# Expert weights fetched in pairs of units with 8 KB per partition, and a tail ordered by token block

## The chip, the core and the metric

The kernel runs on one core of a Trainium2 chip. The metric is the device time of one execution in microseconds (us), as the median of several runs. TensorE is called PE, VectorE DVE, ScalarE ACT, GpSimd POOL and SyncE SP; PEld is PE's loading of stationary weights. 0.2% of the time is 2.4 us.

## What is computed

One layer of an encoder trunk on 256 tokens of 2048 features, all in float32. After a mixer (projections, a long convolution, a spatial gate; not touched by the change) comes a mixture of experts, and one final RMSNorm:

```
h = rms_norm(x, g_ffn)
# top-1 of 4 expert groups, then top-2 of the 4 experts in it: comb[token, expert]
act = silu(h @ w_gate[e]) * (h @ w_up[e])        # 16 experts, w_gate, w_up: (2048, 512)
x  += sum over e of (act * comb[:, e]) @ w_down[e]   # w_down: (512, 2048)
out = rms_norm(x, g_final)
```

## The kernel before

**Units.** All weights pass through SBUF in units of 256 x 512 or 128 x 1024 numbers, 512 KB each: SP starts the transfer into a place of `raw` or `raw_more` (sixteen places in the expert part, `slot_m`), ACT rounds the unit to float32r (`w_hi`, line 487), DVE subtracts that from the unit (`w_lo`, line 896), and PE multiplies both with the tokens and adds in PSUM. The split parts live in a ring of six (`ring`). Semaphores count: `ld[place]` what has landed, `hi_done`, `lo_done` and `unit_done` what ACT, DVE and PE have finished. A place is free again when DVE has split its unit, so SP's `load_m` waits for `lo_done`, always in the order of the units.

**Groups.** The expert part runs over four expert groups (`GROUPS`), in the order that the routing gives, with 96 units each: gate and up of expert 0 (16 units), then for each further expert gate, up (16) and the rows of `w_down` of the expert before (8), and at the end 8 units of `w_down` of the last expert. So 64 units of a group are gate or up. Each group gathers its tokens into 128 slots. In groups of kind 3 (the first and third, p = 0 and 2) a unit takes six matmuls; in groups of kind 2 (p = 1 and 3), where at most 64 slots are used, high and low part of the tokens stand side by side and a unit takes four. In those, eight units (5, 13, 21, 29, 45, 53, 69, 77; `NATIVE`, "whole units") aren't split at all: PE reads them as float32 straight from their place (line 1982), and the place is free when PE is done (`unit_done`).

**Which rows a unit holds.** In group 0 partition p of a unit has rows p and 128 + p of its 256, as two pieces of 2 KB. In groups 1 to 3 it has rows 2p and 2p + 1, one piece of 4 KB. The gathered tokens must stand in the same order; the matmuls of `gather_all` (line 1949) do that by taking every second feature (`c::UK`) as stationary operand. They run during group 0, for eight regions r of 256 features, at units `STORE_AT` = 38 + 5r; ACT and DVE split the tokens of a region ahead of that (`tokens_hi`, `tokens_lo`) into four alternating buffers that are parts of `y_hi` and `y_lo`.

**Order of the work.** Each engine's order is written out by hand: ACT, DVE and PE each walk over the 96 units and run small jobs ("hooks") after given units, among them: `perm_evac` (ACT, after unit 19 in group 0 and 26 in the others), the copy or the fold of the last expert's activations (`act_split_hi` after 87; in kind 2 `silu_folded` after 86 and `act_first_half` after 87, with `product_folded` and `act_second_half` on DVE), for which PE transposes after unit 85 (kind 3) or sums after 81 (kind 2).

**Tail.** After the last unit of the last group y is split (`y_evac`), PE scatters it to the tokens in eight parts (`scatter_own`), DVE adds each into `x2_tok` (`scatter_add`, line 1421), ACT sums squares (`square`, line 749), DVE and POOL make the reciprocal root (`rstd`), DVE and ACT scale and multiply with `g_final`, and SP stores four parts of 512 KB (line 444). There are two blocks of 128 tokens (b) and four pieces of 512 features (q). The order of the parts is s = 2q + b, so both blocks are complete only at the end, and one `rstd` serves both blocks.

The final store waits for its data alone:

```
for b in range(TB):
    for c, done in ((0, "y_out_act"), (1, "y_out_dve")):
        cols = slice(c * W, (c + 1) * W)
        sp.wait_ge(S[done], 2 * b + 2)
        sp.dma_start(out[0, b * P:(b + 1) * P, cols], wide_t[:, b, cols])
```

Of the kernel before, what the change touches and what calls it, by code (L numbers as in the profile page):

```python
# [33 lines left out]
P = 128  # L34
L = 256
# [16 lines left out]
UK = 2  # L52
RAW, SPLIT = 8, 4
# [38 lines left out]
def paired_rows(k):  # L92

    u, j = k // UK, k % UK
    return slice(u * UK * P + j, (u + 1) * UK * P, UK)

# [19 lines left out]
def build(nc, x, w_in, w_hy_out, w_sg_out, w_out, w_gate, w_up, w_down, b_in, filt_w3, hy_skip,  # L116
# [4 lines left out]
    with ctx:  # L121
# [178 lines left out]
        tok_hi = [y_hi[:, n * N:(n + 1) * N].rearrange("p (b f) -> p b f", b=TB) for n in range(4)]  # L300
        tok_lo = [y_lo[:, n * N:(n + 1) * N].rearrange("p (b f) -> p b f", b=TB) for n in range(4)]
# [11 lines left out]
        def _(sp):  # L313
# [7 lines left out]
            def load_m(i8, p, u, src):  # L321
# [5 lines left out]
                if u < RAW:  # L327

                    sp.wait_ge(lo_done, 8 * M8 - RAW + u + 1)
                elif u == RAW:  # L330

                    sp.wait_ge(unit_done, 8 * M8)
                s = u % RAW_M
                sp.dma_start(slot_m(u), src).then_inc(ld[s], 16)
# [54 lines left out]
            def expert(i8, p, pos, e, kinds):  # L389

                for kind in kinds:
                    if kind in "gu":
                        w = (w_gate if kind == "g" else w_up)[0]
                        for u in range(8):
                            block_ = w[bass.ds(e, 1), u * UK * P:(u + 1) * UK * P, :]
                            if 0 < p < GROUPS:
                                src = block_.rearrange("e (p j) n -> p (e j) n", j=UK)
                            else:
                                src = block_.rearrange("e (j p) n -> p (e j) n", p=P)
                            load_m(i8, p, pos, src)  # L400
                            pos += 1
# [64 lines left out]
        def _(act):  # L466
# [14 lines left out]
            def splits_m(i8, i, p, lo_, hi_, hooks={}):  # L481

                for u in range(lo_, hi_):
                    if u not in whole_units(p):
                        act.wait_ge(ld[u % RAW_M], loaded_m(i, u))
# [254 lines left out]
            def square(n, m):  # L740

                b = m % 2
                qs = slice(0, 2) if m < 2 else slice(1 + m // 2, 2 + m // 2)
                act.wait_ge(S["sc_add"], 8 * n + (m + 3))
                before_it = m if m <= 2 else m - 1
                if before_it or not static_le(n, GROUPS - 1):
                    act.wait_ge(S["sumsq3"], 6 * n - 6 * (GROUPS - 1) + before_it)
                junk = bank[:, 4:6] if m < 2 else bank[:, 4 + b:5 + b]
                nc.scalar.activation(junk.rearrange("p q n -> p (q n)"), x2_tok[:, b, qs.start * N:qs.stop * N],
                                     ACT.Square, accum_out=stat[:, 56 + 3 * b + m // 2:57 + 3 * b + m // 2]  # L750
                                     ).then_inc(S["sumsq3"], 1)

            def group(i8, i, p, first, last):
# [56 lines left out]
                if kind == 2:  # L810
                    hooks = {13: [lambda: gate_evac(0)], 19 if first else 26: [perm_evac]}
# [3 lines left out]
                    hooks[86] = [lambda: silu_folded(PER - 1)]  # L815
                    hooks[87] = [lambda: act_first_half(PER - 1)]
# [1401 lines left out]
```

## Time and profile before

| | |
|---|---|
| median of 3 runs | 1215.12 us (1214.18 to 1215.28) |
| profiled execution, whole | 1217.16 us |
| its span | 1214.8 us |
| PE, DVE, ACT busy | 98%, 77%, 60% of the span |
| granted PE clock, mean | 0.994 |
| bytes read from HBM | 326 MB |

The span runs from the first to the last instruction that the profile shows. The expert part begins near 680 us: ACT turns to the units of group 1 near 820 us, of group 2 near 937 and of group 3 near 1075, and to its last unit near 1193; then comes the tail. A window's DMA share is the mean busy share of the sixteen DMA engines; it can read up to 1.04, since a packet is booked where it begins.

### The profile page before, as it was taken

Reading aid. Unit: us, or ns where it says so; the run is one execution under the profiler, and the core shown is the slowest. Engines: PE = TensorE matmul, PEld = TensorE weight load, DVE = VectorE, ACT = ScalarE, POOL = GpSimd, SP = SyncE. Lnnn points to the kernel's source line nnn. Section 1 sums busy time; section 2 is a strip of 40 time slices with the busy share of each in tenths; the row PEclk is TensorE's granted clock in tenths of the full one; section 3 lists DMA queues with packets and bytes.
Section 4 is the critical chain, followed back from the end, with each engine's and each line's share of the span. In section 5 each row is a group of like instructions: output and inputs, shape, how many; then the busy total and the mean of one; then the engine's idle time right before and its main releaser. Section 6 shows DMA issues by size and latency. Waiting matters only on the chain.

```text
span 1214.8 us, 15603 instructions
## 1 busy us (share of the span) xinstructions
PE 1187.9 (98%) x5334; PEld 937.2 (77%) x5334; DVE 933.3 (77%) x1063; ACT 727.3 (60%) x835; POOL 8.1 (1%) x12
## 2 busy tenths in 40 slices
PE   9999999999999999999999999999999999999995
PEld 7788888768778688888888888886667788876763
DVE  5657766667868775555554899879999999889987
ACT  5654455443243344444444688777888788787885
POOL 0000000000000000000000000000000000000001
PEclk9999999999999999999999999999999999999998
DMA  9586655655455466666554899989999999999994
GB/s 348 183 303 176 201 172 179 200 170 156 135 161 167 135 198 199 194 227 241 197 166 129 323 378 385 328 295 362 403 409 401 409 409 409 402 338 396 409 406 153
DMA packets 133404, 329.52 MB, mean 271 GB/s; under 512 B 11500, under 2 KB 12749, under 8 KB 132818
## 3 DMA queue, kind: packets, MB, share of 16 engines
q1 hardware_dynamic: 128112, 319.86, 74.0%
q10 hardware_dynamic: 5218, 8.74, 2.1%
q8 instruction: 39, 0.64, 0.2%
q14 instruction: 35, 0.29, 0.1%
HBM read 326.46 MB, written 2.10 MB: 270 GB/s over the span
## 4 chain that ended last, share of the span: by engine, by line
PE 84%; DVE 10%; DMA 3%; ACT 2%; issue 1%; SPq 1%; ACTq 0%; DVEq 0%
PE bank L1594 15%; PE bank L1595 15%; PE bank L1601 15%; PE bank L1993 7%; PE bank L1988 7%; DVE w_lo L896 5%; PE bank L1990 5%; PE bank L2063 2%; PE bank L2058 2%; PE bank L1727 2%; PE bank L2060 2%; PE bank L1982 2%; DVE w_more L896 1%; DMA raw_more<-in_w_up 1%; DVE w_lo_last L896 1%; PE bank L1745 1%
## 5 line engine op out<-in xcount | busy, mean ns | idle before, releaser
L885 DVE TENSOR_TENSOR w_lo<-raw,w_hi 128x1024 fp32r<-128x1024 f32 x212 | 257.1, 1222 | 179.1 <-ACT w_hi L473 177.1
L473 ACT ACTIVATE w_hi<-raw 128x1024 fp32r<-128x1024 f32 x212 | 223.5, 1059 | 256.9 <-PE bank L1601 256.6
L1594 PE MATMUL bank<-w_hi,feat_hi 128*128 128x512 f32 x632 | 253.7, 401 | 1.5 <-ACT w_hi L473 1.5
L1595 PE MATMUL bank<-w_hi,feat_lo 128*128 128x512 f32 x632 | 246.3, 390 | 0.0
L1601 PE MATMUL bank<-w_lo,feat_hi 128*128 128x512 f32 x632 | 169.2, 389 | 0.0
L896 DVE TENSOR_TENSOR w_lo<-raw_more,w_hi 128x1024 fp32r<-128x1024 f32 x125 | 149.0, 1219 | 10.0 <-ACT w_hi L487 8.1
L896 DVE TENSOR_TENSOR w_lo<-raw,w_hi 128x1024 fp32r<-128x1024 f32 x117 | 139.2, 1218 | 6.1 <-ACT w_hi L487 4.2
L1594 PEld LDWEIGHTS bank<-w_hi,feat_hi 128*128 128x128 f32 x632 | 118.8, 188 | 29.0 <-issue 3.6
L487 ACT ACTIVATE w_hi<-raw_more 128x1024 fp32r<-128x1024 f32 x125 | 128.9, 1054 | 17.7 <-PE bank L1993 9.4
L1595 PEld LDWEIGHTS bank<-w_hi,feat_lo 128*128 128x128 f32 x632 | 118.7, 188 | 26.5 <-issue 2.9
L1601 PEld LDWEIGHTS bank<-w_lo,feat_hi 128*128 128x128 f32 x632 | 118.6, 188 | 25.1
L487 ACT ACTIVATE w_hi<-raw 128x1024 fp32r<-128x1024 f32 x117 | 121.5, 1056 | 24.6 <-PE bank L1993 15.5
L1988 PE MATMUL bank<-w_hi,mid_hi 128*128 128x512 f32 x232 | 80.8, 400 | 0.0
L1993 PE MATMUL bank<-w_lo,mid_hi 128*128 128x512 f32 x232 | 74.0, 400 | 2.2 <-DVE w_lo L896 2.1
L1993 PEld LDWEIGHTS bank<-w_lo,mid_hi 128*128 128x128 f32 x232 | 42.1, 188 | 17.4 <-DVE w_lo L896 9.1
L1988 PEld LDWEIGHTS bank<-w_hi,mid_hi 128*128 128x128 f32 x232 | 42.5, 188 | 14.8 <-ACT w_hi L487 3.2
L2058 PE MATMUL bank<-w_hi,act_hi 128*128 128x512 f32 x136 | 48.6, 396 | 0.0
L1594 PE MATMUL bank<-w_hi,mid_hi 128*128 128x512 f32 x120 | 47.0, 391 | 0.0
L1595 PE MATMUL bank<-w_hi,mid_lo 128*128 128x512 f32 x120 | 46.7, 389 | 0.0
L2063 PE MATMUL bank<-w_lo,act_hi 128*128 128x512 f32 x136 | 42.3, 392 | 0.0
L896 DVE TENSOR_TENSOR w_more<-raw,w_more 128x1024 fp32r<-128x1024 f32 x32 | 39.0, 1219 | 2.6 <-ACT w_more L487 2.2
L896 DVE TENSOR_TENSOR w_lo_last<-raw,w_hi_last 128x1024 fp32r<-128x1024 f32 x31 | 37.8, 1219 | 1.3 <-ACT w_hi_last L487 0.9
(337 smaller groups left out, 1871.1 us busy)
## 6 DMA issues: line engine op xcount, KB each, us to landing
raw<-in_w_in SPq DMA_DIRECT2D x144, 512.0 KB, 4.4
raw<-in_w_gate SPq DMA_DIRECT2D x96, 512.0 KB, 8.2
raw_more<-in_w_up SPq DMA_DIRECT2D x96, 512.0 KB, 8.3
raw<-in_w_down SPq DMA_DIRECT2D x64, 512.0 KB, 10.0
raw_more<-in_w_down SPq DMA_DIRECT2D x64, 512.0 KB, 11.4
raw<-in_w_out SPq DMA_DIRECT2D x32, 512.0 KB, 4.2
raw_more<-in_w_gate SPq DMA_DIRECT2D x32, 512.0 KB, 9.4
raw<-in_w_up SPq DMA_DIRECT2D x32, 512.0 KB, 11.3
```

The source lines that it names most:

```text
L473: nc.scalar.activation(w_hi[:, u % SPLIT], raw[:, u % RAW], ACT.Copy).then_inc(hi_done, 1)
L487: nc.scalar.activation(ring(p, u)[0], slot_m(u), ACT.Copy).then_inc(hi_done, 1)
L885: V.tensor_tensor(w_lo[:, u % SPLIT], slot(u), w_hi[:, u % SPLIT], ALU.subtract).then_inc(lo_done, 1)
L896: V.tensor_tensor(to_lo, slot_m(u), to_hi, ALU.subtract).then_inc(lo_done, 1)
L1594: mm(acc[b], hi[:, k, cols], w_hi[:, s, j], start=first and j == 0, stop=False)
L1595: mm(acc[b], lo[:, k, cols], w_hi[:, s, j], start=False, stop=False)
L1601: last = mm(acc[b], hi[:, k, cols], w_lo[:, s, j], start=False, stop=final and j == UK - 1)
L1988: mm(bank[:, dst], hi[:, k], from_hi[:, j], start=opens and j == 0, stop=False)
L1990: mm(bank[:, dst], lo[:, k], from_hi[:, j], start=False, stop=False)
L1993: last = mm(bank[:, dst], hi[:, k], from_lo[:, j], start=False, stop=closes and j == UK - 1)
L2058: mm(bank[:, dst + j], hi, from_hi[:, j], start=start, stop=False)
L2063: last = mm(bank[:, dst + j], hi, from_lo[:, j], start=False, stop=False)
```

## The change

Four edits come together.

1. In groups 1 to 3 the gate and up weights are fetched two units at a time (`load_pair`): rows 4p to 4p + 3 of 512 go to partition p, one piece of 8 KB, into two neighbouring places. One transfer of 1 MB counts on the semaphore of the even unit alone; ACT (and PE for whole units) wait for it at both units (`loaded_with`, and `loaded_m` counts what the odd place's semaphore is short of). SP waits for both places to be free first. `w_down` and group 0 stay as they are.
2. For the new order of the rows the gather takes every fourth feature; the split tokens lie in two buffers of 512 features instead of four of 256, `tokens_hi` and `tokens_lo` run five units earlier, and PE waits for both halves of a region of 512.
3. Hooks move: `perm_evac` from 19 to 21 and from 26 to 28, the fold or copy of the last expert from 86 and 87 to 87 and 88.
4. In the tail the parts of block 0 come first (t = 4b + q), each into its own bank; four squares of 1024 columns replace two of 1024 and four of 512; variance, `rstd` and output are made block by block.

```diff
+NEAR = 2 * UK
+def in_pair(p, u):
+    return 0 < p < GROUPS and any(0 <= u - at < 16 for at in GATE_AT)
...
         def loaded_m(i, u):
             before_m = M8 if u % RAW_M < RAW else 0
-            return 16 * (96 // RAW_M) * i + 16 * (before_m + u // RAW_M + 1)
+            return 16 * (96 // RAW_M) * i + 16 * (before_m + u // RAW_M + 1 - with_neighbour(i, u))
+        def loaded_with(p, u):
+            return u - u % 2 if in_pair(p + u // 96, u % 96) else u
...
-        tok_hi = [y_hi[:, n * N:(n + 1) * N].rearrange("p (b f) -> p b f", b=TB) for n in range(4)]
+        tok_hi = [y_hi[:, n * W:(n + 1) * W].rearrange("p (b f) -> p b f", b=TB) for n in range(2)]
...
+            def load_pair(i8, p, u, src):
+                place_free(i8, p, u)
+                place_free(i8, p, u + 1)
                 s = u % RAW_M
-                sp.dma_start(slot_m(u), src).then_inc(ld[s], 16)
+                dst = raw[:, s:s + 2] if s < RAW else raw_more[:, s - RAW:s - RAW + 2]
+                sp.dma_start(dst.rearrange("p t j n -> p (t j) n"), src).then_inc(ld[s], 16)
...
-                            if 0 < p < GROUPS:
-                                src = block_.rearrange("e (p j) n -> p (e j) n", j=UK)
+                        if 0 < p < GROUPS:
+                            for u in range(0, 8, 2):
+                                load_pair(i8, p, pos, w[bass.ds(e, 1), u * UK * P:(u + 2) * UK * P, :].rearrange(
+                                    "e (p j) n -> p (e j) n", j=NEAR))
+                                pos += 2
...
             for n, (k, cols) in enumerate(((0, slice(0, TB)), (1, slice(0, TB)), (2, slice(0, 1)), (2, slice(1, 2)),
-                                           (3, slice(0, TB)))):
+                                           (3, slice(0, 1)), (3, slice(1, 2)))):
                 if n == 4:
                     pool.wait_ge(S["gl_in"], 16)
-                    pool.wait_ge(S["sc_add"], 8 * (GROUPS - 1) + 2)
                     for b in range(TB):
+                        pool.wait_ge(S["sc_add"], 8 * (GROUPS - 1) + 4 * b + 1)
...
                 if r >= 4:
-                    act.wait_ge(S["ga_all"], r - 3)
-                nc.scalar.activation(tok_hi[r % 4], wide_t[:, :, r * L:(r + 1) * L], ACT.Copy
+                    act.wait_ge(S["ga_all"], 2 * (r // 2) - 2)
+                nc.scalar.activation(tok_hi[r // 2 % 2][:, :, r % 2 * L:(r % 2 + 1) * L], wide_t[:, :, r * L:(r + 1) * L], ACT.Copy
...
-                b = m % 2
-                qs = slice(0, 2) if m < 2 else slice(1 + m // 2, 2 + m // 2)
-                act.wait_ge(S["sc_add"], 8 * n + (m + 3))
+                b, h = m // 2, m % 2
+                act.wait_ge(S["sc_add"], 8 * n + 2 * m + 2)
...
-                    hooks = {13: [lambda: silu(0)], 19 if first else 26: [perm_evac]}
+                    hooks = {13: [lambda: silu(0)], 21 if first else 28: [perm_evac]}
-                    hooks[87] = [lambda: act_split_hi(PER - 1)]
+                    hooks[88] = [lambda: act_split_hi(PER - 1)]
...
-                        hooks.setdefault(STORE_AT[r] - 1, []).append(lambda r=r: tokens_hi(r))
+                        hooks.setdefault(STORE_AT[r] - 6, []).append(lambda r=r: tokens_hi(r))
...
-            act.wait_ge(S["rstd_ready"], 5)
             for b in range(TB):
+                act.wait_ge(S["rstd_ready"], 5 + b)
...
+            def add_own(n, t):
+                b, q = t // 4, t % 4
+                dve.wait_ge(S["sc_mm"], 8 * n + t + 1)
+                dst = x2_tok[:, b, q * N:(q + 1) * N]
+                V.tensor_tensor(dst, bank[:, q], dst, ALU.add).then_inc(S["sc_add"], 1)
...
-            dve.wait_ge(S["sumsq3"], 6)
-            link(V.tensor_reduce(stat[:, 20:22], stat[:, 56:62].rearrange("p (b q) -> p b q", b=TB), AX, ALU.add))
-            mean_square(3, stat[:, 20:22])
+            def block_norm(b):
+                dve.wait_ge(S["sumsq3"], 2 * b + 2)
+                link(V.tensor_tensor(stat[:, 20 + b:21 + b], stat[:, 56 + 2 * b:57 + 2 * b],
+                                     stat[:, 57 + 2 * b:58 + 2 * b], ALU.add))
+                V.tensor_scalar(var[:, 3, b:b + 1], stat[:, 20 + b:21 + b], 1.0 / D, EPS, ALU.mult, ALU.add
+                                ).then_inc(S["var_ready"], 1)
+            block_norm(0)
             scaled(2)
             scaled(3)
-            dve.wait_ge(S["rstd_ready"], 5)
+            block_norm(1)
             for b in range(TB):
+                dve.wait_ge(S["rstd_ready"], 5 + b)
...
-                pe.wait_ge(S["tok_lo"], r + 1)
+                pe.wait_ge(S["tok_lo"], r - r % 2 + 2)
...
-                            last = mm(bank[:, 3, c * 2 * CAP:(c + 1) * 2 * CAP], half[:, b, c::UK], perm_all[:, b],
+                            last = mm(bank[:, 3, c * 2 * CAP:(c + 1) * 2 * CAP], half[:, b, UK * (r % 2) + c::NEAR], perm_all[:, b],
...
+                def scatter_own(t):
+                    b, q = t // 4, t % 4
+                    if b == 0:
+                        pe.wait_ge(S["yg_lo"], 4 * i + q + 1)
+                    else:
+                        pe.wait_ge(S["sc_add"], 8 * i + t - 3)
+                    scatter(2 * q + b, q)
```

## Rows read from the trace of the kernel before

**Rows 1.** The page: engines over the span, and a costly group.

```profile
PE 1187.9 (98%) x5334; PEld 937.2 (77%) x5334; DVE 933.3 (77%) x1063; ACT 727.3 (60%) x835; POOL 8.1 (1%) x12
...
L1988 PEld LDWEIGHTS bank<-w_hi,mid_hi 128*128 128x128 f32 x232 | 42.5, 188 | 14.8 <-ACT w_hi L487 3.2
```

**Rows 2.** Windows by stage: length, busy per engine, PE clock, DMA share, GB/s.

```profile
800.00:830.00 30.00, 28.94 (x128) 22.64 (x127) 25.19 (x29) 23.36 (x31) 0.00 (x0) 1.00 0.84 295
975.00:1005.00 30.00, 30.00 (x135) 24.59 (x134) 27.89 (x28) 24.16 (x28) 0.00 (x0) 1.00 1.03 409
1066.00:1096.00 30.00, 29.23 (x120) 21.55 (x119) 29.22 (x30) 26.55 (x31) 0.00 (x0) 1.00 0.91 336
1096.00:1126.00 30.00, 30.00 (x127) 20.87 (x126) 28.78 (x30) 23.13 (x28) 0.00 (x0) 1.00 1.02 397
1155.00:1170.00 15.00, 14.75 (x65) 9.93 (x64) 13.18 (x11) 11.35 (x12) 0.00 (x0) 1.00 1.03 409
```

**Rows 3.** Chain of work, 1125 to 1215 us: start, us, what.

```profile
1151.84 15.93 DMA raw_more<-in_w_up
...
1179.17 12.32 DMA raw_more<-in_w_down
```

**Rows 4.** The instructions of line 384.

```profile
L384 SPq DMA_DIRECT2D x_tok<-in_x x2: 354/389/424, 539.2 to 539.6; - x2
```

**Rows 5.** Windows in which the loads of line 384 flow.

```profile
543.00:544.00 1.00, 1.00 (x6) 0.84 (x5) 0.89 (x1) 0.00 (x0) 0.00 (x0) 1.00 0.97 406
544.00:545.00 1.00, 1.00 (x6) 0.81 (x5) 0.00 (x0) 0.71 (x1) 0.00 (x0) 1.00 0.96 393
```

**Rows 6.** Timeline of the SP queue, 1060 to 1215 us.

```profile
1068.72 9.16 SPq L334 DMA_DIRECT2D raw_more<-in_w_up  x8
...
1089.24 10.64 SPq L334 DMA_DIRECT2D raw_more<-in_w_up  x8
...
1147.39 10.27 SPq L334 DMA_DIRECT2D raw_more<-in_w_up  x8
```

**Rows 7.** The page, DMA issues: count, size, median us to landing.

```profile
raw<-in_w_gate SPq DMA_DIRECT2D x96, 512.0 KB, 8.2
```

**Rows 8.** Waits of the SP queue: us in total, times, longest.

```profile
SPq L334 <- PE bank L1982: 43.6, 13, 5.0
```

**Rows 9.** Waits in 1066 to 1192 us: total, times, longest.

```profile
DVE act_lo L1490 <- ACT act_hi L781: 4.2, 1, 4.2
```

**Rows 10.** Timeline of DVE, 1060 to 1070 us.

```profile
1067.47 2.36 DVE L896 TENSOR_TENSOR w_lo<-raw_more,w_hi 128x1024 fp32r<-128x1024 f32 x2 [0.25 <-ACT w_hi L487]
```

**Rows 11.** The instructions of line 1949: ns min/median/max.

```profile
L1949 PEld LDWEIGHTS bank<-perm_all,y_hi x32: 193/195/196, 736.5 to 792.8; 128*128 128x128 f32 x32
```

**Rows 12.** Timeline, 1184 to 1215 us.

```profile
1197.57 4.86 DVE L1421 TENSOR_TENSOR x_tok<-bank,x_tok 128x512 f32<-128x512 f32 x8
...
1199.48 1.03 ACT L749 ACTIVATE bank<-x_tok 128x1024 f32<-128x1024 f32 x1 [2.80 <-DVE x_tok L1421]
...
1200.44 0.19 ACT L749 ACTIVATION_READ_ACCUMULATOR bank<-x_tok 128x1 f32 x1
...
1204.61 0.16 DVE L1567 TENSOR_REDUCE stat<-stat 128x2 f32<-128x6 f32 x1 [2.17 <-ACT bank L749]
...
1204.88 1.28 DVE L1457 TENSOR_TENSOR wide<-x_tok,gl_row 128x512 f32<-128x512 f32 x2
1205.05 1.07 POOL L461 TENSOR_TENSOR rstd<-var,minus_half 128x2 f32<-128x2 f32 x1 [3.51 <-DVE var L902]
...
1206.48 0.72 ACT L870 ACTIVATE wide<-bias,rstd 128x512 f32<-128x512 f32 x1 [1.96 <-POOL rstd L461]
...
1207.84 2.90 SPq L444 DMA_DIRECT2D out<-wide  x4
```

**Rows 13.** Windows of the final store.

```profile
1209.00:1210.00 1.00, 0.00 (x0) 0.00 (x0) 0.00 (x0) 0.04 (x1) 0.00 (x0) 0.50 0.99 401
1213.00:1214.00 1.00, 0.00 (x0) 0.00 (x0) 0.00 (x0) 0.00 (x0) 0.00 (x0) 0.50 0.90 352
```

More of the change, by code:

```diff
@@ L260, in loaded_m, with with_neighbour @@
             before_m = M8 if u % RAW_M < RAW else 0
-            return 16 * (96 // RAW_M) * i + 16 * (before_m + u // RAW_M + 1)
+            return 16 * (96 // RAW_M) * i + 16 * (before_m + u // RAW_M + 1 - with_neighbour(i, u))
+        def with_neighbour(i, u):
+            if u % 2 == 0:
+                return 0
+            end = 96 * i + u if static_le(i, GROUPS - 1) else 96 * GROUPS - 1
+            return sum(1 for n in range(u % RAW_M, end + 1, RAW_M) if in_pair(n // 96, n % 96))
+        def loaded_with(p, u):
+            return u - u % 2 if in_pair(p + u // 96, u % 96) else u
         def comb_slot(n):
@@ L393, in expert @@
                         w = (w_gate if kind == "g" else w_up)[0]
-                        for u in range(8):
-                            block_ = w[bass.ds(e, 1), u * UK * P:(u + 1) * UK * P, :]
-                            if 0 < p < GROUPS:
-                                src = block_.rearrange("e (p j) n -> p (e j) n", j=UK)
[L398 to L401, printed above, removed]
+                        if 0 < p < GROUPS:
[4 more added lines that the diff above has]
+                        else:
+                            for u in range(8):
+                                load_m(i8, p, pos, w[bass.ds(e, 1), u * UK * P:(u + 1) * UK * P, :].rearrange(
+                                    "e (j p) n -> p (e j) n", p=P))
+                                pos += 1
                     elif kind == "r":
@@ L740, in square @@
             def square(n, m):
-                b = m % 2
-                qs = slice(0, 2) if m < 2 else slice(1 + m // 2, 2 + m // 2)
-                act.wait_ge(S["sc_add"], 8 * n + (m + 3))
[L745 to L751, printed above, removed]
+                b, h = m // 2, m % 2
+                act.wait_ge(S["sc_add"], 8 * n + 2 * m + 2)
+                if m >= 2 or not static_le(n, GROUPS - 1):
+                    act.wait_ge(S["sumsq3"], 4 * n - 4 * (GROUPS - 1) + m - 1)
+                nc.scalar.activation(bank[:, 4 + 2 * h:6 + 2 * h].rearrange("p q n -> p (q n)"),
+                                     x2_tok[:, b, h * W:(h + 1) * W], ACT.Square,
+                                     accum_out=stat[:, 56 + m:57 + m]).then_inc(S["sumsq3"], 1)
             def group(i8, i, p, first, last):
@@ L810, in group @@
                 if kind == 2:
-                    hooks = {13: [lambda: gate_evac(0)], 19 if first else 26: [perm_evac]}
+                    hooks = {13: [lambda: gate_evac(0)], 21 if first else 28: [perm_evac]}
                     for e in range(1, PER):
@@ L838, in group @@
                     y_evac_here(3)
-                    for m in range(6):
+                    for m in range(4):
                         square(i, m)
@@ L1396, in tokens_lo @@
                 dve.wait_ge(S["tok_hi"], r + 1)
-                V.tensor_tensor(tok_lo[r % 4], wide_t[:, :, r * L:(r + 1) * L], tok_hi[r % 4],
-                                ALU.subtract).then_inc(S["tok_lo"], 1)
+                half = slice(r % 2 * L, (r % 2 + 1) * L)
+                V.tensor_tensor(tok_lo[r // 2 % 2][:, :, half], wide_t[:, :, r * L:(r + 1) * L],
+                                tok_hi[r // 2 % 2][:, :, half], ALU.subtract).then_inc(S["tok_lo"], 1)
             def take_lo(n, q):
@@ L1526, in group @@
                         y_evac(i, q)
-                    for s in range(8):
-                        scatter_add(i, s, s % 4)
+                    for t in range(8):
+                        add_own(i, t)
                     return
@@ L2076, in scatter_last @@
                     scatter(s, 2 + s % 2)
[L2078 to L2084 removed]
+                def scatter_own(t):
+                    b, q = t // 4, t % 4
+                    if b == 0:
+                        pe.wait_ge(S["yg_lo"], 4 * i + q + 1)
+                    else:
+                        pe.wait_ge(S["sc_add"], 8 * i + t - 3)
+                    scatter(2 * q + b, q)
                 def perm_transpose():
@@ L2127, in group @@
                 if last:
-                    for q in range(4):
-                        scatter_own(q)
+                    for t in range(8):
+                        scatter_own(t)
             for g in range(GROUPS):
```

38 lines of the change are left out of this document (17 added, 21 removed).

## The prediction

> **What bounds the kernel now.** I read the head of the page first, then the windows by stage, then the chain of work that ended last over its final 90 us. The head shows TensorE (PE) busy for 98% of the span [rows 1], which says little, since overlapping matmuls count as busy also while their start is held back. The windows tell the stages apart [rows 2]. In the expert part (from about 680 us) three engines need nearly the same time for one unit of weights, that is one 512 KB transfer, one split by ScalarE (ACT) and VectorE (DVE), and four or six matmuls. In 975 to 1005 us (group 2, six matmuls a unit) PE is busy for 30.00 of 30 us and DVE for 27.89: PE leads there, and the DMA engines, also full (share 1.03 at 409 GB/s), are only filling the sixteen places ahead of it. In the last stretch (from 1066 us, the last units of group 2 and then group 3 with four matmuls a unit) DVE is busy for 29.22 of 30 us at first, with the DMA at 0.91 and 336 GB/s; from 1096 us on the DMA engines are full (1.02, later 1.03). The chain then says who ends it: 15.93 us of it lie in one transfer of `w_up` and 12.32 us in one of `w_down` [rows 3]. So the last group starts bound by DVE and PE and ends bound by the DMA, and after its last transfer, which lands near 1192 us, some 22 us of tail follow (scatter, squares, norm, store). The profiled execution took 1217.16 us for a span of 1214.8, so 2.4 us lie outside the span. It is 2.0 us above the median of 1215.12. I take differences from the span and subtract them from the median.
>
> **Part 1, runs of 8 KB.** In groups 1 to 3 the gate and up weights are 64 of 96 units; two units now come in one transfer, with 8 KB in one piece per partition where it was 4 KB. A unit at 4 KB costs 524288 B / 409 GB/s = 1.282 us [rows 2]. For 8 KB pieces there is a row too: the two 1 MB loads of `x` at L384 have 8 KB a partition and go out at 539.2 and 539.6 us [rows 4], and in two windows in which they flow the engines moved 406 and 393 GB/s at shares of 0.97 and 0.96 [rows 5], or 414 GB/s at full share; 4 KB pieces make 409/1.03 = 397. The ratio is 1.043 at most. Two windows of 1 us are coarse (packets are booked where they start), so between no gain and 0.043 I take 0.03: 0.04 us a unit. Below nothing: pieces of 8 KB that go slower than two of 4 KB. These windows speak against that, but x comes from another tensor, so I keep it as a rival.
>
> The price counts only where the DMA sets the end. Group 2 is led by PE, group 1 by DVE and PE, with ACT and DMA just keeping up; I take nothing from them. In the last group the issues show it: `w_up` of the second expert goes out from 1089.24 to 1099.88, and its last two units fall at the start of the full stretch; after them come four runs of 8 gate or up units, the last from 1147.39 on [rows 6]. That makes 34 units by 0.04 = **1.4 us**; bounds are 0 and, if all 56 issued after 1068.72 counted, 56 x 0.055 = 3.1 us.
>
> A rule of the Trainium skill speaks against this gain: "DMA: Bandwidth & Descriptors", section "Why small descriptors are slow (HBM only)", puts a fixed overhead of about 3 cycles on a packet that takes its bytes/32 cycles. By it 8 KB saves 3 of 262 cycles, 1.1% or 0.015 us a unit, and this term would be an estimated 0.5 us in place of 1.4.
>
> **What pairing costs.** A pair waits until both places are free, and both units are ready only when both have landed: up to one unit, 1.28 us, later for the first. What hides it on the way in is the queue: a gate unit lands 8.2 us after its issue in the median [rows 7], so six others are in flight. What hides it on the way out is that the last 16 units of every group are `w_down` and stay single; ACT and DVE work off a unit in about 1.14 us against 1.28 of transfer, and have caught up the one late unit before unit 95. Four of the 32 pairs of the last group hold a place that a whole unit used (5, 13, 29 and 53, read by PE at L1982, so 21, 29, 45 and 69 wait for PE); there SP waits for PE, 43.6 us in 13 waits over both groups, 5.0 the longest [rows 8]. Their first halves now wait too. Queued behind are only later loads. I cost it at 0; without the queue it is 1.28 us for each such pair. Fewer SP issues (half of 192) save nothing, since SP waits anyway.
>
> **Part 2, hooks moved by a unit or two.** At the end of group 2 ACT stops at the hook after unit 87 until PE has passed unit 85 and transposed; DVE idles for 4.2 us behind it [rows 9], and then runs back to back from 1067.47 [rows 10]. With the hook after unit 88 ACT splits one unit more in the stall. That is one unit of DVE, 1.14 us, at the end of groups 0 and 2. DVE isn't alone on the path, though: PE idles for only 1.06 us in 800 to 830 and 0.77 in 1066 to 1096 [rows 2], and PE's own work closes in once it waits less. Between 0 and 1.14 each I take 0.7, together **1.4 us**. At groups 1 and 3 the fold moves from 86 to 87 and its second half to 88; PE starts unit 88 at most 0.5 us later and waits for DVE's split there anyway: 0. `perm_evac` two units later shortens a stall of ACT that DVE's ring covers: 0. The tokens are split five units earlier in group 0, with one DVE operation still just ahead of each even gather, as now; PE leads there, and the gather's weight loads with a stride of 2 elements take 195 ns [rows 11] against 188 of the contiguous ones [rows 1]. A stride of 4 has no row; 7 ns more again for each of 64 loads would be 0.4 us, and I cost it at 0 and leave the 0.4 to the range.
>
> **Part 3, the tail.** All in [rows 12]. The eight adds run from 1197.57, 0.6 us each, last one done at 1202.5; the new order (block 0 first) leaves that as it is. Today two squares of 1024 columns (1.03 and 0.19 for the accumulator) and four of 512 keep DVE waiting until 1204.6. Four of 1024 columns need 1.24 each. Square 0 can start after the second add (1198.9), 1 after the fourth (1200.1), 2 after the sixth (1201.4), 3 after the eighth (1202.6), and ends at 1203.85. The norm of block 0 no longer waits for that: its add and scale start after the last DVE add at 1202.5, `var` is there at 1202.9, GpSimd's power of 1.07 us ends at 1204.0, and ACT begins block 0's output 0.36 us later (today 1206.12 to 1206.48), at 1204.4, just after it is free from squaring. Today it begins at 1206.48. The first store goes out 1.36 us after that (1207.84 today), so at 1205.8, **2.05 us** earlier. Block 1: DVE is in `scaled` until 1204.2 (1.28 us for two), `var` at 1204.6, power until 1205.7, ACT from 1206.1, output complete at 1207.5. That is early enough, because the store itself then sets the end: its 2.1 MB take 5.1 us at some 410 GB/s; a window in its middle has 401, and the one from 1213 on 352, so that the bytes end near 1213.9, 0.9 us before the end of the span, and began near 1208.8, 0.9 us after the first issue, without a gap [rows 13]; and the second megabyte is due only at 1209.3. So the end moves by the first issue: 2.05 us, between 1.2 (if block 0's norm is held up by the 0.6 us operations around it) and 2.4.
>
> **Sum.** 1.4 + 1.4 + 2.05 = 4.85 us: the profiled execution would take 1212.3, and the median 1215.12 - 4.85 = 1210.3 us, 0.4% faster. What a measurement can tell from no change is 0.2%, 2.4 us, so the bound lies at 1212.7.
>
> **Rivals.**
> (a) Only the tail pays. The two halves of a pair become ready together, which gives back what 8 KB saves, and PE takes over at both boundaries (its idle time is small, [rows 2]). Against it: PE does idle there, and the last units are single. 1215.1 - 2.05 = 1213.1, within 0.2%.
> (b) All of it pays: the DMA was holding back group 1 as well (ACT was near its landings), 120 units by 0.055 = 6.6, with 2.3 and 2.05: 10.9 us, 1204.2. Against it: DVE has 29.22 busy of 30 us.
> (c) The other side: the queue runs dry at pairs that wait for PE. Place: the pairs with units 21, 29, 45, 69 of groups 1 and 3. Price 1.28 us each where nothing else is in flight, eight pairs, 10.2 us: 1215.1 - 4.85 + 10.2 = 1220.5. It decides once four pairs lose all of it (the gain is gone), and is slower by 0.2% with six. For it: in 1066 to 1096 the DMA has a share of 0.91 and is not full. Against: 8.2 us in flight in the median [rows 7].
> (d) 8 KB pieces change nothing, the rest is as forecast: 1215.1 - 3.45 = 1211.7, inside the forecast's range. By the rule of the Trainium skill above ("DMA: Bandwidth & Descriptors") it would be an estimated 1211.2.
>
> **Chances.** The forecast with (d): 0.55; (a) 0.22; (b) 0.11; (c) 0.12. The forecast's own range is 1208.5 to 1212.3. The range for 8 in 10 takes in (a) and half the way to (b): 1207.0 to 1214.0. Faster by over 0.2%: 0.55 x 0.95 + 0.11 + a little of (a) = 0.67; within: the rest of (a), of the forecast and of a mild (c) = 0.22; slower: 0.11.
>
> **What the new profile would show.** Right: GB/s of about 420 in windows of the last group in which only gate and up weights flow, against 409; the DMA rows still in the chain at its end; the DVE wait for `act_hi` at the end of groups 0 and 2 shorter by 1.1 us; the last landing 2 to 3 us earlier; squares over before 1203.9 on today's clock, the first store 2 us ahead of today's place, and the store still gapless. Wrong: shares below 0.9 with SP waiting for PE after the pairs named in (c); a landing that comes early but a chain through DVE or PE instead; a gap between the stores of the two blocks, which would put the norm of block 1 on the path. What would make it wrong is above all that PE is nearer to the bound than its idle time says.

## The result: slower by 0.2%

The changed kernel takes **1218.98 us** in the median (7 runs, 1217.45 to 1219.75) beside 1216.52 us of the kernel before (7 runs on the same chip, 1214.18 to 1217.08). The ratio is **1.0021 (1.0011 to 1.0031)**, 2.5 us more. Forecast were 1210.3 us with a range of 1207.0 to 1214.0, so both the time and the sign were missed. Differences in us to the kernel before are worked out from the ratio, here and below; the difference of two medians can be up to 0.8 us away from it (7.0 beside 7.8 for e1_gather4). The profiled execution took 1219.11 us for a span of 1217.3, against 1217.16 and 1214.8.

**What the profile after shows.** The page first; its issue row answers to [rows 7].

```profile
PE 1193.1 (98%) x5334; PEld 943.5 (78%) x5334; DVE 933.3 (77%) x1065; ACT 726.4 (60%) x831; POOL 9.0 (1%) x13
...
raw<-in_w_gate SPq DMA_DIRECT2D x36, 1024.0 KB, 9.0
```

PE is busy 5.2 us longer and PEld 6.3 us longer than in [rows 1], with the same number of matmuls. The same matmuls have become dearer somewhere. The instructions of the gather's line (ns, min/median/max) say where:

```profile
L1986 PEld LDWEIGHTS bank<-perm_all,y_hi x32: 307/319/329, 736.5 to 798.9; 128*128 128x128 f32 x32
L1986 PE MATMUL bank<-perm_all,y_hi x32: 279/396/396, 736.7 to 799.0; 128*128 128x256 f32 x32
L1986 PEld LDWEIGHTS bank<-perm_all,y_lo x32: 329/329/332, 736.9 to 799.3; 128*128 128x128 f32 x32
```

A stationary load that took 195 ns [rows 11] now takes 319 to 329, and the matmul behind it is held back with it: 396 ns for 281 in the kernel before, whose line is the first of these. The other two are from the chain of 735 to 800 us, the eight matmuls of one gather before and after (start, us):

```profile
L1949 PE MATMUL bank<-perm_all,y_hi x32: 278/281/285, 736.7 to 792.9; 128*128 128x256 f32 x32
```

```profile
736.89 0.95 PE bank L1949 x8
```

```profile
736.84 1.75 PE bank L1986 x8
```

The windows by stage (columns as in [rows 2]):

```profile
800.00:830.00 30.00, 30.00 (x137) 24.64 (x136) 24.36 (x28) 22.99 (x28) 0.00 (x0) 1.00 0.81 297
975.00:1005.00 30.00, 30.00 (x135) 24.53 (x134) 28.68 (x29) 23.92 (x27) 0.00 (x0) 1.00 1.02 416
1066.00:1096.00 30.00, 30.00 (x129) 23.11 (x128) 26.72 (x28) 24.01 (x29) 0.00 (x0) 1.00 0.86 324
1096.00:1126.00 30.00, 29.77 (x124) 20.39 (x124) 28.67 (x31) 22.33 (x26) 0.00 (x0) 1.00 0.97 391
...
1155.00:1170.00 15.00, 14.61 (x58) 8.92 (x56) 13.30 (x12) 10.37 (x12) 0.00 (x0) 1.00 1.01 419
```

Against [rows 2] the 8 KB pieces flow faster wherever the queue is full: 416 GB/s for 409, and 419 at a share of 1.01 for 409 at 1.03. But from 1066 to 1126 the share is down, 0.86 and 0.97 for 0.91 and 1.02: the queue has less in it (the changed kernel is some 4 us later here, so the windows don't hold quite the same units). SP's waits for PE answer to [rows 8], 57.9 us in 14 waits for 43.6 in 13:

```profile
SPq L335 <- PE bank L2020: 41.6, 8, 6.3
...
SPq L347 <- PE bank L2020: 16.3, 6, 3.8
```

DVE's wait at the end of group 2 is shorter by 1.4 us than in [rows 9]:

```profile
DVE act_lo L1519 <- ACT act_hi L802: 2.8, 1, 2.8
```

The chain of waits (1125 to 1218 us) still holds the transfers of [rows 3]. New in it is a stretch in which DVE waits for nothing that the profile shows:

```profile
1153.93 15.78 DMA raw_more<-in_w_up
...
1184.77 11.91 DMA raw_more<-in_w_down
...
1206.20 1.32 issue
```

The timeline of the tail, beside [rows 12]:

```profile
1201.33 4.87 DVE L1450 TENSOR_TENSOR x_tok<-bank,x_tok 128x512 f32<-128x512 f32 x8
...
1206.23 1.03 ACT L770 ACTIVATE bank<-x_tok 128x1024 f32<-128x1024 f32 x1
1207.20 0.19 ACT L770 ACTIVATION_READ_ACCUMULATOR bank<-x_tok 128x1 f32 x1
1207.61 0.16 DVE L1599 TENSOR_TENSOR stat<-stat 128x1 f32<-128x1 f32 x1 [1.42 <-ACT bank L770]
...
1208.04 0.92 POOL L484 TENSOR_TENSOR rstd<-var,minus_half 128x1 f32<-128x1 f32 x1 [2.28 <-DVE var L1601]
1208.99 0.72 ACT L891 ACTIVATE wide<-bias,rstd 128x512 f32<-128x512 f32 x1 [1.61 <-POOL rstd L484]
...
1210.35 2.96 SPq L467 DMA_DIRECT2D out<-wide  x4
```

Line 1599 needs only block 0's squares, over by 1205.0. Yet it starts at 1207.61, 1.4 us after the last add. The wait of 1.42 us for ACT that the row names isn't what held it: ACT's part was long done.

**Where the time went.** The table is worked out from the traces: how much later (+) or earlier DVE ends its split of a unit than in the trace before. Its last two rows follow the first store and the end of the span. The names of experiments are explained below. The first row, ahead of every edit's effect, is the drift between two executions of the same work, up to 1.2 us, and has to be taken off each column.

```
group unit  before    after  e2_contig  e4_hooks  e5_pair4k  e6_pair8k  e9_tail_hooks  e12_fold90
  0    30   722.45   -0.03    -0.30     -1.23      -1.09      -0.24        +0.24        -0.08
  0    84   803.71   +6.50    +0.03     -1.44      -1.28      -0.20        +0.04        -0.09
  1     0   824.92   +5.06    -1.40     -2.88      -1.28      -0.21        -1.40        -2.96
  1     6   831.79   +5.06    -1.40     -2.88      -1.28      -0.20        -1.40        -2.18
  2    84  1058.78   +5.03    -1.41     -2.89      -0.38      -0.21        -1.46        -2.22
  2    90  1070.97   +3.90    -2.55     -4.02      -0.38      -0.21        -2.58        -6.74
  3     6  1085.85   +3.90    -2.54     -4.02      -0.38      -0.20        -2.59        -3.36
  3    36  1123.45   +3.93    -2.53     -3.96      -0.36      -0.18        -2.55        -3.29
  3    48  1135.93   +3.93    -2.52     -3.95      +1.19      -0.18        -2.55        -3.29
  3    60  1149.94   +4.99    -1.53     -3.95      +2.71      +0.61        -2.54        -3.29
  3    95  1195.26   +3.76    -2.84     -4.22      +1.29      -0.52        -1.61        -3.95
first store 1207.84  +2.51
span end    1214.8   +2.5
```

Read down the column "after". 6.5 us are lost by the end of group 0. The +0.58 at unit 36 stands ahead of the first gather, where ACT and DVE now split tokens earlier; it isn't kept where the gather is fast (e2_contig has +0.70 there and +0.03 at unit 84). The rest comes bit by bit while the gathers run, +1.57 at 54, +3.23 at 60, and then 0.8 more about every six units; 1.44 come back at the fold of group 0 and 1.13 at that of group 2. 1.06 go at units 48 to 60 of group 3, where the DMA takes over, and 1.23 come back by unit 95. The pairs alone can't be blamed for the 1.06: e1_gather4, which has no pairs, goes from +5.28 to +6.26 at the same units. The kernel before has little to spare there (its split of unit 54 ends 3.2 us after that unit landed, and 2.3 us is what that takes when ACT and DVE stand ready). The tail gives 1.25 (12.58 us from the last split to the first store before, 11.33 after), and from the first store to the end of the span it is 6.97 us in both.

### The profile page after: what moved, and what is told of

The parts are those of the page before. It is cut to its first block, busy times and chain, and to the rows that moved or that the text cites. A ratio compares the mean times of both kernels' runs of the same rounds, so it can differ in the third digit from the quotient of the medians.

```text
span 1217.3 us, 15439 instructions
## 1 busy us (share of the span) xinstructions
PE 1193.1 (98%) x5334; PEld 943.5 (78%) x5334; DVE 933.3 (77%) x1065; ACT 726.4 (60%) x831; POOL 9.0 (1%) x13
## 4 chain that ended last, share of the span: by engine, by line
PE 84%; DVE 10%; DMA 3%; ACT 1%; SPq 1%; issue 1%; DVEq 0%; ACTq 0%
PE bank L1631 15%; PE bank L1632 15%; PE bank L1638 15%; PE bank L2031 8%; PE bank L2026 7%; DVE w_lo L917 5%; PE bank L2028 5%; PE bank L2101 2%; PE bank L2096 2%; PE bank L1764 2%; PE bank L2098 2%; PE bank L2020 2%; DMA raw_more<-in_w_up 1%; DVE w_lo_last L917 1%; PE bank L1782 1%; PE bank L1986 1%
```

## The experiments

The kernels ran in three groups, each on one chip beside runs of the kernel before: e1 to e4 (its median there 1216.36 us), e5, e6, e8 and e9 (1216.24), and e7 and e11 to e13 (1215.99). e1, e6 and e7 gather the tokens in an order that doesn't match their weights, so they give another result; what they load and multiply is of the same size.

### The gather's stride

**e1_gather4**: edit 2 alone on the kernel before, stride 4 as in the change.

```diff
-  half[:, b, c::UK]
+  half[:, b, UK * (r % 2) + c::NEAR]
```

> The kernel before with edit 2 alone: split tokens in two buffers of 512 features, split five units earlier, the gather reads every fourth feature, PE waits for both halves. The weights keep their old order of rows, so the gathered tokens don't match them and the result is another one. Theory S (the stationary operand with a stride of four elements loads more slowly: 195 to 319 or 329 ns a load in the two traces, on a path where PE leads): slower by 6.5 to 7.3 us, a ratio near 1.0057, with the loss growing by 0.8 to 0.9 us at each of eight gathers. Rival W (PE waits at the even gathers for the tokens' second half, or ACT and DVE are pushed by the earlier splits): slower too, but with idle PE before the even gathers and none at the odd ones. Rival N (the loss in group 0 comes from the DMA side of the change): within 0.5 us of before.

Measured: 1223.4 us, ratio 1.0064 (1.0050 to 1.0078), 7.8 us more. In its trace 6.3 us are lost from its own start to unit 84 of group 0, and 0.7 more in group 3 (+5.28 at unit 36, +5.97 at unit 95). The loads take what they take in the changed kernel:

```profile
L1951 PEld LDWEIGHTS bank<-perm_all,y_hi x32: 308/319/329, 735.2 to 797.6; 128*128 128x128 f32 x32
```

**e2_contig**: the changed kernel, but the split tokens are written sorted by the remainder of the feature, so that the gather reads 128 neighbours.

```diff
-  tok_hi = [... .rearrange("p (b f) -> p b f", b=TB) for n in range(2)]
+  tok_hi = [... .rearrange("p (b c j) -> p b c j", b=TB, c=NEAR) for n in range(2)]
...
-  half[:, b, UK * (r % 2) + c::NEAR]
+  half[:, b, UK * (r % 2) + c]
```

> The changed kernel, but ACT and DVE write the split tokens sorted (features 4j + c of a region of 512 in four runs of 128), so that the gather's stationary operand is contiguous; all waits, hooks and buffers are those of the changed kernel. Theory S: the loads take 188 to 195 ns again, the loss of 6.5 us in group 0 is gone, and the time is 1219.0 - 6.5 = about 1212.5, a ratio to before near 0.9967. Rival W: no better than the changed kernel, ratio near 1.002. It can fall between if ACT's reads with a stride of four (or DVE's) are slower, 16 operations of 0.6 to 0.7 us; PE leads there, so I expect nothing of it on the path.

Measured: 1213.66 us, 0.9980 (0.9971 to 0.9989), 0.4% less than the changed kernel. The loads are the fast ones, a gather takes 0.95 us in the chain as in the kernel before, and in the table 6.5 us of loss in group 0 become 0.3:

```profile
L1988 PEld LDWEIGHTS bank<-perm_all,y_hi x32: 187/188/192, 736.2 to 792.7; 128*128 128x128 f32 x32
```

```profile
736.58 0.95 PE bank L1988 x8
```

ACT and DVE now write with a stride instead; DVE is up to 2.6 us later than at its own start in between (unit 54), and the table shows nothing of it left at unit 84. e2 keeps the earlier splits and the waits for both halves, so these aren't the cause (rival W), and e1, which has no transfers in pairs, rules out the DMA side (rival N). So the slow loads explain more than the whole loss; without them the change is faster by 0.2%, not by the 0.4% forecast. The 0.9967 expected of e2 lies just outside the interval.

**e7_strides** (one run) loads the gather's operand with stride 1, 2, 3 and 8 elements of 4 bytes, in turn:

```diff
+  if r < 2:   ... half[:, b, c * P:(c + 1) * P] ...
+  elif r < 4: ... half[:, b, c:c + 2 * P:2] ...
+  elif r < 6: ... half[:, b, c:c + 3 * P:3] ...
+  else:       ... half.rearrange("p b f -> p (b f)")[:, c + b::8] ...
```

> e1_gather4 with another step between the elements of the stationary operand at each two of the eight gathers: 1, 2, 3 and 8 elements of 4 bytes (the last across both blocks of tokens; the gathered values aren't those that the weights need). One look at the duration of the weight loads: 188, 195 and 329 ns are known for 1, 2 and 4. If the cost goes with the bytes that a row of 128 elements spans, 3 lies near 260 and 8 near 600; if it has two levels, 3 and 8 are at 329.

Measured, in the instructions of the four lines:

```profile
L1954 PEld LDWEIGHTS bank<-perm_all,y_hi x8: 187/188/189, 737.0 to 745.6; 128*128 128x128 f32 x8
...
L1956 PEld LDWEIGHTS bank<-perm_all,y_hi x8: 193/195/196, 753.2 to 761.7; 128*128 128x128 f32 x8
...
L1958 PEld LDWEIGHTS bank<-perm_all,y_hi x8: 252/256/262, 768.8 to 777.9; 128*128 128x128 f32 x8
...
L1960 PEld LDWEIGHTS bank<-perm_all,y_hi x8: 321/334/337, 785.2 to 795.6; 128*128 128x128 f32 x8
```

Strides of 1, 2, 3, 4 (from e1) and 8 take 188, 195, 256, 319 and 334 ns. The price is all but nothing at 8 bytes, half at 12, nearly full at 16, and almost flat from there. Neither pattern that was expected holds: 3 lies near 260 as by the first, 8 near 329 as by the second. The Trainium skill has the rule: "Advanced Engine Details and Errata", section "SBUF Cachelines", says that SBUF is read in lines of 16 bytes and that it takes at least two hits on a line to hide the access. By it a stride of 2 (two hits) is free and a stride of 4 (one hit) isn't; the rows for 1, 2, 4 and 8 agree, and 3, at which some lines are hit twice and some once, lies between.

### The tail and the hooks

**e3_tail**: edit 4 alone on the kernel before.

```diff
-                    for m in range(6):
+                    for m in range(4):
                         square(i, m)
...
+            block_norm(0)
             scaled(2)
             scaled(3)
...
+            block_norm(1)
...
-                    for q in range(4):
-                        scatter_own(q)
+                    for t in range(8):
+                        scatter_own(t)
```

> The kernel before with edit 4 alone (parts of block 0 first, four squares, norm and output by block). By the prediction's sum: faster by 2.05 us, ratio 0.9983. By the trace of the changed kernel: DVE's branch over the code of the general case lets its next instruction begin only 2.9 us after the branch, which the longer squares of before hid but for 0.7 us; so faster by 1.25 us, ratio 0.9990, with DVE idle for about 1.4 us after the last add though the first two squares are done.

Measured: 1214.9 us, 0.9990 (0.9981 to 0.9999), 1.2 us less. From the end of the last split to the first store it takes 11.40 us.

**e4_hooks**: edit 3 alone on the kernel before.

```diff
-  hooks[87] = [lambda: act_split_hi(PER - 1)]
+  hooks[88] = [lambda: act_split_hi(PER - 1)]
```

> The kernel before with edit 3 alone (hooks one or two units later). By the prediction's sum (PE takes over): faster by 1.4 us. By the shifts of DVE's splits in the changed kernel's trace (1.44 us gained at the end of group 0, 1.13 at the end of group 2): the whole unit counts at both places, and up to 2.5 us are gained, unless the DMA takes it back in group 3; then 1.1 to 1.4 us. Ratio between 0.9979 and 0.9990.

Measured: 1214.31 us, 0.9987 (0.9978 to 0.9996), 1.6 us less. In the table it gains 1.44 and 1.13 us at the two folds, and keeps them to unit 95 (-1.23 to -4.22, with 0.4 more of drift between).

**e9_tail_hooks**: edits 3 and 4 together, nothing else.

> The kernel before with edits 3 and 4 (hooks and tail) and nothing else: weights and gather as before. If the parts add, the two single runs (ratios 0.9987 and 0.9990) make 0.9977, 1213.6 us beside a before of 1216.4. Against e2_contig (all four edits with a contiguous gather, ratio 0.9980) it tells what pairs of 8 KB are worth at all: if it is level with e2_contig, nothing.

Measured: 1212.21 us, **0.9965 (0.9953 to 0.9977)**, 4.2 us less. The two small edits alone beat the whole change by nearly 7 us, and come out ahead of the 0.9977 that their single runs add up to, at the edge of the interval.

**e8_nobranch**: e2_contig without the code for a further pass and the branches over it.

```diff
-  with dve.If(more != 0):
-      ...                  # the same on SP, ACT and PE
```

> e2_contig without the code of the general case (a second pass over all experts, for tokens that don't fit; it isn't taken with these inputs) and without the branches over it on all engines. Theory B (DVE's next instruction begins 2.9 us after its taken branch, ACT's 2.6 us): DVE goes on right behind its last add, the norm of block 0 starts 1.4 us earlier, ACT's output with it, and the time falls by 1.3 us against e2_contig, ratio to before near 0.997. Rival (DVE waited for something of the squares): DVE stays idle for 1.4 us behind the adds and the time stays.

Measured: 1210.1 us, 0.9951 (0.9936 to 0.9966); its median is 3.6 us under that of e2_contig, which ran in another group, and its span 2.0 us shorter. Its timeline has the norm of block 0 right behind the last add, with no wait:

```profile
1194.30 4.86 DVE L1429 TENSOR_TENSOR x_tok<-bank,x_tok 128x512 f32<-128x512 f32 x8
...
1199.20 0.16 DVE L1553 TENSOR_TENSOR stat<-stat 128x1 f32<-128x1 f32 x1
...
1201.93 2.96 SPq L456 DMA_DIRECT2D out<-wide  x4
```

From the last split (ends 1191.98) to the store it takes 9.95 us, 1.5 less than e2_contig's 11.5. In the changed kernel's trace the record of DVE's compare-and-branch stands at 1204.64 and DVE's next instruction at 1207.52, 2.9 us on; the eight adds, still under way, hide half of it. So taking out the branches explains 1.5 of the 2.0 us between the two spans; the rest, and the further 1.6 us between the medians, aren't explained (its code is shorter on all four engines).

ACT has such a branch too, and e8 leaves out both. In the changed kernel's trace ACT's branch stands at 1206.24 and its next record at 1208.88, 2.6 us on; the reciprocal root is there at 1208.96. So without DVE's branch alone ACT could have begun its output only some 0.1 us earlier. In the kernel before ACT's branch at 1203.43 held its output until 1206.48, though the root was there at 1206.12, and DVE's, at 1200.89, was over at 1203.88, ahead of the last square at 1204.52.

### Pairs

**e5_pair4k**: two units per transfer on the kernel before, in pieces of 4 KB as there.

```diff
+  load_pair(i8, p, pos, ... "e (t p j) n -> p (e t) j n", t=2, j=UK)
```

> The kernel before with the gate and up weights of groups 1 to 3 in pairs of units per transfer, but each unit still in its own piece of 4 KB per partition: pairing alone, with half the transfers and the old size of a piece. Forecast's view (pairing is hidden): within 0.5 us of before. Rival (c), the queue runs dry at pairs that wait for PE: up to 1.28 us for each of eight pairs; the trace of the changed kernel shows about 1.1 us lost in group 3 where the DMA takes over, so 1 us slower, ratio 1.001.

**e6_pair8k**: the same with the change's pieces of 8 KB.

```diff
-  "e (t p j) n -> p (e t) j n", t=2, j=UK
+  "e (p j) n -> p (e j) n", j=NEAR
```

> The same with one piece of 8 KB per partition, as in the change, and nothing else (the tokens are still gathered in the order of 4 KB rows, so the result is another one). Against the run with pieces of 4 KB this prices the size of a piece: by the forecast 34 units by 0.04, 1.4 us faster than e5_pair4k; no gain if pieces don't matter. Against before: between 0.4 us slower and 1.4 us faster, ratio 0.9988 to 1.0003. The GB/s of full windows in the last group should read near 418 instead of 409.

Measured: e5 1217.97 us, **1.0016 (1.0007 to 1.0026)**; e6 1215.93 us, **0.9998 (0.9989 to 1.0006)**. Pairing costs 1.9 us, and 8 KB pieces give 2.0 us back. The windows of e5, then of e6:

```profile
1126.00:1140.00 14.00, 14.00 (x64) 9.95 (x63) 12.44 (x12) 9.75 (x11) 0.00 (x0) 1.00 1.03 411
1155.00:1170.00 15.00, 14.22 (x60) 9.00 (x60) 12.58 (x11) 11.05 (x11) 0.00 (x0) 1.00 1.02 409
```

```profile
1126.00:1140.00 14.00, 14.00 (x64) 9.94 (x63) 14.00 (x13) 11.19 (x13) 0.00 (x0) 1.00 1.01 418
1155.00:1170.00 15.00, 14.26 (x61) 9.43 (x61) 13.13 (x12) 11.18 (x13) 0.00 (x0) 1.00 1.01 418
```

In e5 the landings of group 3 slip against those of the kernel before by +0.2 us at unit 6, +1.8 at 12, +3.3 at 18 and +6.6 at 30 (the second unit of a pair lands with or after the first; odd and even differ by 1 to 2 us here); the landed units still waiting for ACT and DVE cover that. From unit 42 on nothing is waiting, and DVE loses 3.1 us until unit 60. Another 0.9 us were lost before, late in group 1 and at the start of group 2 (-1.28 at unit 0 of group 1, -0.38 at unit 84 of group 2), and 1.4 come back by unit 95. ACT's waits for units that haven't landed, from 1126 to 1160 us, are longer in e5 than in e6:

```profile
ACT w_hi L511 <- DMA raw_more<-in_w_gate: 2.6, 3, 1.5
```

```profile
ACT w_hi L511 <- DMA raw_more<-in_w_gate: 1.1, 1, 1.1
```

But e1_gather4, whose units come one by one, has e6's row too, so that row is no sign of pairs:

```profile
ACT w_hi L488 <- DMA raw_more<-in_w_gate: 1.1, 1, 1.1
```

That pairing costs is shown by e5's time. That the slip of the landings is how it costs is argued from one trace, not shown.

**e11_late_pairs**: e2_contig, with pairs only from unit 40 of a group on; earlier units come one by one from the same rows.

```diff
-  any(0 <= u - at < 16 for at in GATE_AT)
+  any(0 <= u - at < 16 for at in GATE_AT[2:])
```

> e2_contig (all four edits, contiguous gather), with pairs only for the experts 2 and 3 of each group (from unit 40 on); gate and up of experts 0 and 1 come as single units of the same rows in pieces of 4 KB. Theory Q (a pair costs where the queue is short: in the trace of e5_pair4k the landings of group 3 fall 2 us back between units 6 and 36, while SP waits for two places; later they don't): the 2 us come back, 1 us or more faster than e2_contig, and 1.2 us faster than e9_tail_hooks, for 32 units of 8 KB by 0.04. Rival (pairs cost by their landing together, everywhere): no faster than e2_contig, and slower than e9_tail_hooks.

Measured: 1212.9 us, 0.9975 (0.9966 to 0.9984), not told apart from e2_contig. ACT's longest wait from 1126 to 1160 us is now 2.4 us, for a gate unit:

```profile
ACT w_hi L516 <- DMA raw<-in_w_gate: 2.8, 2, 2.4
```

The 1 us or more that was expected to come back isn't seen, and e11 isn't faster than e9 either. So the early pairs aren't shown to be what costs; where in a group a pair is cheap stays open.

### A further step

**e12_fold90**: e9_tail_hooks, with the copy of the last expert's activations in groups of kind 3 after unit 90.

```diff
-  hooks[88] = [lambda: act_split_hi(PER - 1)]
+  hooks[90] = [lambda: act_split_hi(PER - 1)]
```

> e9_tail_hooks (hooks and tail, no pairs), with the copy of the last expert's activations in groups 0 and 2 after unit 90 instead of 88 (ACT and DVE). Theory D (each unit that ACT and DVE split during their stall is a whole unit of DVE gained, since DVE leads behind it): two more units at two places, another 2 to 4.5 us. Rival (PE or the DMA takes over): the shift of DVE's splits shows it, but the last landing doesn't follow; 0 to 1 us.

Measured: **1211.38 us, 0.9959 (0.9946 to 0.9971)**, the fastest kernel here that computes everything: 5 us under the kernel before, 7.6 under the changed one. It isn't told apart from e9, though: the 2 us or more that were expected of the step didn't come. How the fold's wait went, first in e9 and then in e12 (780 to 830 us):

```profile
ACT act_hi L778 <- PE bank L2049: 3.5, 1, 3.5
DVE act_lo L1494 <- ACT act_hi L778: 2.6, 1, 2.6
```

```profile
ACT act_hi L778 <- PE bank L2049: 0.7, 1, 0.7
```

DVE no longer waits. The -6.74 at unit 90 of group 2 is no gain yet, since e12 splits that unit ahead of the copy and the kernel before behind it. Six units into the next group e12 is ahead of e9 by 0.5 us after the first of the two places and still by 0.5 after the second (each from its own first row): the second gave nothing more. Its lead of 2.0 us at unit 95 comes with e9's last landings, which slipped by 1.4 us, so it isn't shown to be the step's. In the windows of 800 to 830 us PE takes over, 29.66 us busy in e9 and 30.00 in e12:

```profile
800.00:830.00 30.00, 29.66 (x134) 23.95 (x132) 26.60 (x30) 23.64 (x31) 0.00 (x0) 1.00 0.89 322
```

```profile
800.00:830.00 30.00, 30.00 (x135) 24.12 (x134) 27.82 (x31) 24.09 (x30) 0.00 (x0) 1.00 0.94 333
```

**e13_late_fold90**: the same step on e11_late_pairs.

> Both: e11_late_pairs with the copy after unit 90. If both gains hold and add, 3 us or more faster than e9_tail_hooks, near 1209. If the DMA has become the bound of group 3, pairs of 8 KB are worth more here than without the later hook.

Measured: 1212.49 us, 0.9965 (0.9952 to 0.9977), not told apart from e11 or e12. The 1209 that were expected if both gains added were missed.

## Why the prediction was wrong

**The gather, the step that failed.** The prediction wrote: "A stride of 4 has no row; 7 ns more again for each of 64 loads would be 0.4 us, and I cost it at 0". The runs showed 124 to 134 ns more than at a stride of 2 for each load. Eight matmuls of a gather take 1.75 us in the chain, and 0.95 with fast loads (e2), so eight gathers cost 8 x 0.8 = 6.4 us, all on PE, which leads in group 0; 6.5 in the trace of the changed kernel and 6.3 in that of e1, whose time is up by 7.8 (6.1 to 9.5), 0.7 of it lost in group 3. Two rows, 188 and 195 ns, were drawn out into a straight line across a step that lies between them and stride 4. The bound from above was missing: a load at twice the stride of the nearest row needed an upper end well above 195 ns. This one term turned the sign.

**Pairing, costed at 0.** Measured 1.9 us (0.9 to 3.2) at 4 KB. It goes the way of rival (c), but far below its 10.2 us: the eight named pairs don't lose 1.28 us each. By e5's trace the pairs of the first part of group 3, where the DMA had a share of only 0.91 [rows 2], take something from the stock of landed units, and the price falls due at units 42 to 60. "Six others are in flight" counted the transfers but not the landed units that the slip eats up. This reading is argued: e11, without the early pairs, didn't get the price back, and e1, without any, lost 1 us at those units.

**8 KB pieces.** Forecast 1.4 us, measured 2.0 (e6 against e5, whose intervals just fail to touch). The rate was right: 418 to 419 GB/s for 409 make 1.251 to 1.254 us a unit for 1.282, 0.03 for my 0.04. Over 34 units that is 1.0 us; the rest goes with the shorter loss at the pairs, 0.8 us in e6 for 3.1 in e5 between units 36 and 60 of group 3. The rule of the Trainium skill ("DMA: Bandwidth & Descriptors", section "Why small descriptors are slow (HBM only)") makes 1.1% of it; the windows show 2.2 to 2.4%.

**Hooks.** Forecast 0.7 each, measured 1.44 and 1.13 in the trace of after and of e4 (e4's ratio allows 0.5 to 2.7 us for both). The step that was too low is "PE's own work closes in": it didn't within this step, and a whole unit of DVE and more was gained at the first place. In e12, with two units more asked of it, it did.

**The tail.** Forecast 2.05, measured 1.25 (trace) and 1.2 (e3). Its squares ran as forecast, the last over 8.4 us after the last split (1207.4 against 1199.0), and the store stayed gapless (414 GB/s in the window from 1213 us). What failed is "its add and scale start after the last DVE add": 1.4 us pass first. Before the change the squares ended later than the branch, and hid it. POOL and ACT returned 0.5 us of that, with 0.92 for 1.07 us and a gap of 0.03 for 0.36 us between them. That 0.36, which the sum took along as the way from POOL to ACT, was ACT's own branch; and with ACT held by it until 1208.88, "just after it is free from squaring" fails too.

**Together.** By the traces: 6.5 - 2.6 (hooks) - 0.2 (pairs of 8 KB) - 1.25 (tail) = 2.5 us, the difference of the spans. The 0.2 is 1.06 lost and 1.23 regained in group 3. The ratios of e1, e3, e4 and e6 add up to +0.39%, each to about 0.1%, beside the +0.21% measured. Whether pairs of 8 KB are worth anything beside the other edits stays open. e9 without them (0.9965) and e2 with them (0.9980) ran in different groups with overlapping intervals, and by the table e2's last split is 0.7 us further ahead of its own start than e9's.

## What to carry to other kernels

An access pattern isn't free because a similar one is: if a change doubles a stride, measure the load at that stride, or sort the data where it is written (e2), before anything that depends on it. Fetching in larger transfers paid by the rate here and cost by pairing, and the two cancelled (e6, 0.9998). And when a wait is taken off an engine, look at what it covered, on every engine of the path: here a branch on DVE and another on ACT.

## What the runs showed of the hardware

- Stationary loads of 128 x 128 float32r took 188, 195, 256 to 263, 319 to 329 and 334 to 340 ns in the median at strides of 1, 2, 3, 4 and 8 elements (e7, and e1 for 4).
- From a taken branch over unused code to the engine's next record it was 2.9 us on DVE and 2.6 on ACT in the changed kernel, 3.0 on both in the kernel before. The Trainium skill ("Runtime: NRT & Kernel Launch", section "Instruction fetch mechanics") tells of a stall for fetching the target of a branch outside the window already fetched. In e8, without the branch, DVE goes on 0.04 us after its last add, for 1.41 in the changed kernel; that the time goes to the fetch no run here shows.
- In the full windows of group 3 (1126 to 1140 and 1155 to 1170 us) pieces of 8 KB flowed at 414 to 422 GB/s at a share of 1.01, those of 4 KB at 408 to 411 at 1.02 to 1.03.
- Two executions were up to 1.7 us apart (e11's trace beside the one before) by the start of the expert part, ahead of any edit, so spans of single profiles don't settle terms of 1 us. Shifts within a trace tell more, but a shift isn't always an edit's own: e1's 1.0 us at units 48 to 60 of group 3 has no edit there.
